# Retention heads: four more state slots, head-norm sums on TensorE, raw keys in the value buffers, and the query rotation moved behind the norm

### What is the reference?

```python
def mixer_retention(x, pos, s_ret, w_in, gn, w_out):
    q, k, v, g = split_cols(x @ w_in, RET_SIZES)
    qh = rope(heads(q, H_C), pos)
    kh = rope(heads(k, H_C), pos) * (DK_C ** -0.5)
    log_gamma = jnp.log1p(-jnp.exp2(-5.0 - jnp.arange(H_C, dtype=F32)))
    ...
    o, s_ret = chunk_gated_linear_attention(qh, kh, heads(v, H_C), log_g, s_ret)
    o = merge(headnorm(o, gn)) * jax.nn.silu(g)
    return o @ w_out, s_ret
```

### What does the change do?

- States of samples 4 to 7 get slots of their own: `rS1` in the memory of the mixed output's high and low parts (blocks 0 to 3 of `hid`), for the last head `rS1_last` in the buffers of raw and rotated queries and keys and of cos and sin. They are loaded at the head's start (when the units before it are done), in the last head after the fifth score. ScalarE waits for the four stores out of `rS1` before it writes the mixed output.
- `old_states(1)` moves from (7, 2) to (6, 1); `own_tokens`, `place_old`, the last four `new_states`, `mean` and `variance` each move up by two to five quarters.
- The sums of the head norm: `mean` is 8 ones-matmuls over the four output blocks, accumulated in PSUM, and `variance` 8 over the four squares, two behind each of the quarters of unit 9. VectorE's and GpSimd's additions go.
- The keys' raw parts go to the value buffers `rv`, so the raw queries may stay in `rz`. VectorE rotates the queries after the copy of key part 0 and the low half behind it, ahead of the copy of key part 1; it rotates the keys after the first two additions of the output projection.

The diff, cut to its core:

```diff
+    second_at = [spare - 4 * T * 4, spare - 4 * T * 4 + 16 * P * 2, spare + 4 * T * 4, spare + 4 * T * 4 + 16 * P * 2]
+    rS1 = [sb(f"rS1_{b}", [2, 4 * P], where=second_at[b]) for b in range(4)]
+    last_at = [free, free + (2 + 2) * T * 4, free + (2 + 2) * T * 4 + 32 * P, at[0] - 2 * T * 4]
+    rS1_last = [sb(f"rS1_last_{b}", [2, 4 * P], where=last_at[b]) for b in range(4)]
+    def state(b, last_head):
+        return rS0[:, b, :, :] if b < 4 else (rS1_last if last_head else rS1)[b - 4][:, :, :]
...
             def mean():
-                pe.wait_ge(S("rsummed"), count("rsummed", R(3, 3)))
+                pe.wait_ge(S("ro_out"), count("ro_out", R(5, 5)))
                 pe.wait_ge(S("rstate_out"), count("rstate_out", R(2, 2)))
+                for vb in range(4):
+                    for a in range(2):
+                        last = nc.tensor.matmul(ps[:, 4 + a, 0:TH], lhsT=ones[:, :],
+                                                rhs=ro[:, vb, a * TH:(a + 1) * TH],
+                                                start=(vb == 0), stop=(vb == 3))
+                last.then_inc(S("rmean"), 1)
+
+            def variance(vb):
+                if vb == 0:
+                    pe.wait_ge(S("rcent"), count("rcent", R(4, 4)))
+                pe.wait_ge(S("rsq"), count("rsq", R(vb + 1, 4)))
                 for a in range(2):
-                    last = nc.tensor.matmul(ps[:, 4 + a, 0:TH], lhsT=ones[:, :], rhs=sqsum[:, a * TH:(a + 1) * TH],
-                                            start=True, stop=True)
+                    last = nc.tensor.matmul(ps[:, 4 + a, 0:TH], lhsT=ones[:, :], rhs=sq[:, vb % 2, a * TH:(a + 1) * TH],
+                                            start=(vb == 0), stop=(vb == 3))
+                last.then_inc(S("rvar" if vb == 3 else "rsq_read"), 1)
...
-                (6, 0): [lambda: prompt_state(0)], (6, 2): [lambda: prompt_state(1)],
-                (7, 2): [lambda: old_states(1)], (7, 3): [own_tokens, lambda: place_old(0)],
-                (8, 0): [lambda: place_old(1)], (8, 1): [lambda: new_states(2, 0)],
-                (8, 2): [lambda: new_states(2, 1)], (8, 3): [lambda: new_states(3, 0)],
-                (9, 0): [lambda: new_states(3, 1), mean], (10, 1): [variance],
+                (6, 0): [lambda: prompt_state(0)], (6, 1): [lambda: old_states(1)],
+                (6, 2): [lambda: prompt_state(1)], (6, 3): [own_tokens, lambda: place_old(0)],
+                (7, 0): [lambda: place_old(1)], (7, 1): [lambda: new_states(2, 0)],
+                (7, 2): [lambda: new_states(2, 1)], (7, 3): [lambda: new_states(3, 0)],
+                (8, 0): [lambda: new_states(3, 1)], (8, 1): [mean], (9, 0): [lambda: variance(0)],
+                (9, 1): [lambda: variance(1)], (9, 2): [lambda: variance(2)], (9, 3): [lambda: variance(3)],
...
                 projection(n + 8, u + 8, between={
-                    0: [lambda: place_old(1), lambda: new_states(2, 0)],
-                    1: [lambda: new_states(2, 1), lambda: new_states(3, 0)],
-                    2: [lambda: new_states(3, 1), mean], 5: [variance]})
+                    0: [lambda: new_states(3, 1)], 1: [mean], 4: [lambda: variance(0), lambda: variance(1)],
+                    5: [lambda: variance(2), lambda: variance(3)]})
...
+            if not last_head:
+                act.wait_ge(S("rS1_out"), count("rS1_out", R(64, 64)))
+            if not last_head:
+                step(10)
             for vb in range(4):
                 act.wait_ge(S("rmix"), count("rmix", R(vb + 1, 4)))
                 nc.scalar.activation(hid[0][:, vb, :], ro[:, vb, :], ACT.Copy).then_inc(S("rmixh"), 1)
             if not last_head:
-                step(10)
                 step(11)
...
             tail[2]()
-            rotate(rq, "rot_q0", 1, 1)
             split(n + 4)
-            dve.wait_ge(S("rot_q0"), count("rot_q0", R(1, 1)))
-            dve.wait_ge(S("rot_q1"), count("rot_q1", R(1, 1)))
-            scaled(rz[:, 0, :], u + 2)
+            tail[3]()
+            scaled(rv[:, 0, :], u + 2)
             split(n + 5)
-            scaled(rz[:, 1, :], u + 3)
-            rotate(rk, "rot_k0", 2, 3)
+            rotate(u, R, rz, rq, "rot_q0", 1, 1)
+            scaled(rv[:, 1, :], u + 3)
...
-                for q, kk in ((), ((0, 0), (0, 1), (1, 0)), ((1, 1),), ())[gb]:
+                for q, kk in ((), ((0, 0), (0, 1), (1, 0)), ((1, 1),), ((2, 0), (2, 1)))[gb]:
...
             queries_keys(n + 8, u + 8, lambda k, per: R(k + per, per), 
-                         [lambda: (summed(), new_states(2, 0), new_states(2, 1)),
-                          lambda: (new_states(3, 0), new_states(3, 1), centred(), gated()), normed])
+                         [lambda: (new_states(3, 0), new_states(3, 1), centred()), gated, normed,
+                          lambda: dve.wait_ge(S("rgate"), count("rgate", R(4, 4)))])
+            turned = lambda: rotate(u + 8, lambda k, per: R(k + per, per), rv, rk, "rot_k0", 2, 3)
             if before_last:
+                turned()
                 return
             for m in range(NB):
+                if m == 2:
+                    turned()
...
+            def second_states():
+                reached = early(pool, count("unit", u))
+                pool.wait_ge(S("ones"), 1)
+                pool.wait_ge(S("unit"), reached)
+                for b in range(4, NBAT):
+                    if last_head and b == 5:
+                        pool.wait_ge(S("rscores"), count("rscores", R(5, 5)))
+                        pool.wait_ge(S("qd"), count("qd", R(1, 1)))
+                    pool.dma_start(state(b, last_head), d["s_ret"][Lin(BATCHES[b], NBAT, i).value()]).then_inc(S("rS1_in"), 16)
```

More of the change, by code:

```diff
@@ L841, in old_states @@
                     pe.wait_ge(S("rnew"), count("rnew", R(8, 16)))
+                if r:
+                    pe.wait_ge(S("rS1_in"), count("rS1_in", Lin(64, 64, i)))
                 for j in range(4):
-                    pe.wait_ge(S(f"rS0_in{j}"), count(f"rS0_in{j}", Lin(16 * (r + 1), 32, i)))
+                    if not r:
+                        pe.wait_ge(S(f"rS0_in{j}"), count(f"rS0_in{j}", Lin(16, 16, i)))
                 for kk in range(2):
@@ L847, in old_states @@
                         last = nc.tensor.matmul(ps[32 * j:32 * j + 32, 7, :], lhsT=qd[:, kk, LS * b:LS * b + 32],
-                                                rhs=rS0[:, j, kk, :], start=(kk == 0), stop=(kk == 1))
+                                                rhs=state(4 * r + j, last_head)[:, kk, :], start=(kk == 0), stop=(kk == 1))
                 last.then_inc(S("rold"), 1)
@@ L1463, in retention_head @@
                 .then_inc(S("ro_out"), 1)
+            step(7)
+            silu(3)
             step(8)
@@ L2078, in lb_at, with rotate @@
             return bounds[:, 0, i, :]
[L2080 to L2091 removed]
+        def rotate(u, R, src, dst, done, first, k):
+            dve.wait_ge(S(f"taken{(u + k).mod(2)}"), count(f"taken{(u + k).mod(2)}", (u + k).div(2) + 1))
+            if done == "rot_k0":
+                dve.wait_ge(S("rot_q0"), count("rot_q0", R(1, 1)))
+            nc.vector.tensor_tensor(dst[:, 0, :], src[:, 0, :], cosT[:, :], ALU.mult)
+            nc.vector.tensor_tensor(rtd[:, :], src[:, 1, :], sinT[:, :], ALU.mult).then_inc(S("rot_a"), 1)
+            dve.wait_ge(S("rot_a"), count("rot_a", R(first, 2)))
+            nc.vector.tensor_tensor(dst[:, 0, :], dst[:, 0, :], rtd[:, :], ALU.subtract).then_inc(S(done), 1)
+        def queries_keys(n, u, R, norm_steps=None):
+            tail = norm_steps or [lambda: None] * 4
             tail[0]()
@@ L2546, in retention_head, with next_states @@
                 .then_inc(S("kdm"), 1)
-            def reload(b):
-                reached = early(pool, count(f"rS_out{b % 4}", Lin(16 * (b // 4 + 1), 32, i)))
+            if last_head:
+                second_states()
+            def next_states(b):
+                reached = early(pool, count(f"rS_out{b}", R(16, 16)))
                 pool.wait_ge(S("ones"), 1)
-                pool.wait_ge(S(f"rS_out{b % 4}"), reached)
-                ahead = Lin(BATCHES[(b + 4) % NBAT] + (b + 4) // NBAT * NBAT, NBAT, i)
-                pool.dma_start(rS0[:, b % 4, :, :], d["s_ret"][ahead.value()])\
-                    .then_inc(S(f"rS0_in{b % 4}"), 16)
+                pool.wait_ge(S(f"rS_out{b}"), reached)
+                pool.dma_start(rS0[:, b, :, :], d["s_ret"][Lin(BATCHES[b] + NBAT, NBAT, i).value()])\
+                    .then_inc(S(f"rS0_in{b}"), 16)
             def store_prompt():
@@ L2567, in retention_head @@
                 for b in (2 * q, 2 * q + 1):
-                    pool.dma_start(out["ret_s"][Lin(BATCHES[b], NBAT, i).value()], rS0[:, b % 4, :, :])\
-                        .then_inc(S(f"rS_out{b % 4}"), 16)
+                    pool.dma_start(out["ret_s"][Lin(BATCHES[b], NBAT, i).value()], state(b, last_head))\
+                        .then_inc(S(f"rS_out{b}" if b < 4 else "rS1_out"), 16)
```

(15 more changed lines are left out.)

64 lines of the change are left out of this document (24 added, 40 removed).

### Where does the old version spend its time?

One profiled execution on the slowest core, in us unless ns is written; L12 is line 12 of the kernel. 1 busy time (PEld: TensorE's weight loads), 2 busy tenths in 40 slices (PEclk: granted clock), 3 DMA queues, 4 the chain that ended last, 5 costly groups with the idle time before them and its releaser, 6 DMA issues. The chain is left out here.

```text
span 2933.9 us, 52054 instructions
## 1 busy us (share of the span) xinstructions
PE 2690.8 (92%) x19034; PEld 2544.1 (87%) x19034; DVE 1950.6 (66%) x2888; ACT 1255.2 (43%) x2279; POOL 1435.9 (49%) x1469
## 2 busy tenths in 40 slices
PE   7899999899888999998899999789897979899997
PEld 7899998788788999998899998586786869899996
DVE  8877767765658787648877863352626247877765
ACT  4565543222134556544565552122122224565552
POOL 4677735442326777515687741120303115677731
PEclk9999999999989999999999999999898989999998
DMA  3223321121112332321233332422324232223321
GB/s 124 80 87 103 91 100 59 59 72 48 42 58 72 95 92 88 103 86 60 76 95 97 92 106 83 156 66 108 112 80 141 73 107 71 77 88 104 92 91 54
DMA packets 109059, 255.92 MB, mean 87 GB/s; under 512 B 12496, under 2 KB 37216, under 8 KB 108816
## 3 DMA queue, kind: packets, MB, share of 16 engines
q1 hardware_dynamic: 96192, 206.73, 22.3%
q0 software_dynamic: 12624, 45.98, 4.4%
HBM read 227.88 MB, written 24.77 MB: 86 GB/s over the span
## 5 line engine op out<-in xcount | busy, mean ns | idle before, releaser
L1809 DVE TENSOR_TENSOR wl<-ps,wh 128x512 fp32r<-128x512 f32 (+1 forms) x480 | 303.8, 633 | 151.2 <-ACT ps L1249 84.4
L1574 DVE TENSOR_TENSOR wl<-raw,wh 128x1024 fp32r<-128x1024 f32 x169 | 224.7, 1329 | 218.3 <-ACT wh L1087 217.7
L960 PE MATMUL ps<-ff_x_high,wh 128*128 128x288 f32 x1152 | 342.1, 297 | 4.7 <-DVE ff_c L1837 3.6
L960 PE MATMUL ps<-ff_x_low,wh 128*128 128x288 f32 x1152 | 341.3, 296 | 0.0
L960 PE MATMUL ps<-ff_x_high,wl 128*128 128x288 f32 x1152 | 340.4, 295 | 0.0
L578 PE MATMUL ps<-xh,wh 128*128 128x288 f32 x1248 | 300.4, 323 | 32.3 <-DVE xl L1596 19.2
L1087 ACT ACTIVATE wh<-raw 128x1024 fp32r<-128x1024 f32 x169 | 178.1, 1054 | 317.4 <-PE ps L556 189.9
L1249 ACT ACTIVATE ps<-ff_w_sums 128x512 f32<-128x512 f32 (+1 forms) x352 | 190.9, 551 | 274.6 <-POOL ff_w_sums L2489 267.2
L960 PE MATMUL ps<-ff_x_high,ff_more_high 128*128 128x288 f32 x864 | 257.6, 298 | 24.6 <-DVE ff_hidden L1846 10.3
L578 PEld LDWEIGHTS ps<-xh,wh 128*128 128x128 f32 x1248 | 207.2, 196 | 80.7 <-issue 59.0
L578 PE MATMUL ps<-xh,wl 128*128 128x288 f32 x1248 | 274.2, 302 | 0.0
(11 more groups left out here) (337 smaller groups left out, 7510.9 us busy)
## 6 DMA issues: line engine op xcount, KB each, us to landing
raw<-in_w SPq DMA_DIRECT2D x169, 512.0 KB, 3.5
raw<-in_w SPq DMA_DIRECT2D x288, 256.0 KB, 2.6
raw<-in_w SPq DMA_DIRECT2D x192, 192.0 KB, 2.3
rS<-in_s_ret POOLq DMA_DIRECT2D x32, 512.0 KB, 6.3
out_ret_s<-rS POOLq DMA_DIRECT2D x32, 512.0 KB, 3.7
x<-in_xT SPq DMA_DIRECT2D x8, 288.0 KB, 6.0
out_yT<-x SPq DMA_DIRECT2D x8, 288.0 KB, 2.2
S<-in_s_hgrn POOLq DMA_DIRECT2D x4, 512.0 KB, 3.6
```

What stands on the lines that cost most here:

```text
L960: last = nc.tensor.matmul(bank(w, q), lhsT=slot(w, q, wt)[:, t], rhs=rhs, start=(k == 0 and (wt, r) == (0, 0) and q in (1, 5, 2)), stop=(k ...
L1574: nc.vector.tensor_tensor(wl[:, n.mod(2), :], raw[:, n.mod(NRAW), :], wh[:, n.mod(2), :], ALU.subtract)\
L1809: nc.vector.tensor_tensor(slot(w, q, 1)[:, c], src[:, c], slot(w, q, 0)[:, c], ALU.subtract)\
```

### How fast was the old version?

| | us |
|---|---|
| median of 3 runs (2933.3 to 2936.47) | 2936.27 |
| the profiled execution's own time | 2935.47 |
| its span in the profile | 2933.9 |
| TensorE matmuls busy in the span | 2690.8 (92%) |
| VectorE / GpSimd / ScalarE busy | 1950.6 / 1435.9 / 1255.2 |

### What was predicted before the run?

TensorE, busy nine tenths of the span, was taken as the bound, so only its stops and slowed clock could be won back. Gains of 93.3 less losses of 42.3 gave 51.0 us off 2935.5: 2885 us, range 2872 to 2904.

### Faster or slower?

Faster: a run takes 1.6% less time than it did.

The changed kernel takes 2891.9 us (median of 4 runs, 2889.75 to 2893.71) against 2935.86 for the kernel before in the runs beside it: ratio 0.984 with a 95% interval of 0.983 to 0.985, 44 us faster. The forecast was 2885 with a range of 2872 to 2904. The profiled execution took 2892.44 us.

A forecast was written before the change was run, and what follows sets the result against it.

The forecast's parts named there:

- Idle time: TensorE's waits for sample states (24.3 us), GpSimd's sum of squares (21.8) and VectorE freeing bank pairs (16.6) go: 62.7 us.
- the half units: Output projection, heads 0 and 1: the second half unit waits 2.4 us for the copy of key part 1, 4.8 together.
- head 3's keys: Between heads 2 and 3: TensorE waits 6.8 us for rotated keys inside the next unit, 9.6 lost with the low clock.
- the phase's start: Start of the retention phase: query rotation behind the last low half adds 2.3 us to a 4.2 us wait for keys.
- the last head: Its three smaller waits, 9.3 us, become 5.3: about 1.8 before half unit 6 and 3.5 before the second projection.
- Ones-matmuls: Head norm sums: 12 more matmuls a head at 0.48 us, 23.0 us lost in exchange for 21.8 us of waiting.
- The clock: Low TensorE clock behind gaps: 6.8 us in each of heads 0 to 2, 6.2 in the last; 26.6 us gone.
- The query rotation: VectorE, behind the head norm: part 0 is copied in time; waits of 5.2 to 5.9 us before the projection go.
- A: Rival: query rotation meets GpSimd's subtractions and takes 5.8 us, not 2.3, in heads 0 and 1; 2894 us, chance 0.20.
- B: Rival: the new state loads land behind unit 6, so the wait for states stays with its clock; 2918 us, chance 0.04.
- C: Rival: ScalarE waits for four state stores before its high half after unit 10; 2951 us at 42 us to land, chance 0.03.
- E: The end of a head's unit 11 on TensorE, the last full unit; subtractions were forecast to end 1.4 to 3.0 us later.

The follow-up runs named there:

- the second: The profile of a repeat of the changed kernel with nothing edited: 2890.61 us.
- the run with additions: Against the changed kernel, the mean's sum over blocks by VectorE additions and the variance's by GpSimd additions again, not ones-matmuls: 2880.46 us.
- The run with the rotation ahead: Against the changed kernel, VectorE's query rotation put ahead of the copy of key part 0 again: 2890.14 us.

### Why was the prediction right, and where not?

The forecast of 2885 was 6 to 7 us too low. In the first profile the phase fell 3.1 us short of the 51.0 that were forecast and began 4.8 later; in the second it fell short by 8.7. Of that, 1 to 2 us are idle time and the rest is clock.

- **Idle time.** The prediction took 62.7 + 4.0 us of idle time away and put 0.9 + 4.8 + 6.8 + 2.3 back: 51.9 net. Measured: 50.7 and 49.9 in the two profiles. Gap by gap: the half units 2.83 for 2.4, head 3's keys 7.63 for 6.8, the phase's start 6.35 for 4.2 + 2.3, the last head 1.61 and 3.36 for 1.8 and 3.5, the first variance 0.3 once instead of three times.
- **Ones-matmuls.** 0.48 us each was right to the hundredth for the variance (the records of two lie 0.96 us further apart than the quarter of 1.59 between them); the mean's eight took 4.04, 0.505 each. Taking them out again lowered TensorE's busy time by 17 to 22 us, clock included, for the 23.0 predicted.
- **The clock, the term that was mis-sized.** "26.6, all gone with the gaps" less the 1.7 and 2.8 that come back left 22.1 us. Measured, as 23.0 of matmuls less the rise of busy time (2.8 and 7.6): 20 and 15. The price of a drop behind a gap of 2.4 to 2.8, half of 1.7 each time, has no fixed counterpart: behind that gap the 6 us had a clock of 0.72 and 1.00 in the first profile and 0.72 and 0.50 in the second, that is a loss of 1.7 and 0, then 1.7 and 3.0 us. The first pair sums to the forecast's 1.7, but by a drop and none, which is luck; the second costs 3.0 more. Where the other 2 to 4 us went is not shown. The clock behind the gap at the phase's start was not counted; it was 0.58 over 6 us before (1784.37 to 1790.37), 0.75 and 0.53 after.
- **The cause of one gain.** "The 21.8 us of waiting for GpSimd go in exchange" for the ones-matmuls: in the run with additions 16.3 of the 21.8 are gone without them, by the own slots alone. The total did not suffer, since both sides of the exchange were in the sum, but the prediction saw a part that pays for itself where there was a loss of 10 us. The gap in the earlier trace rows names GpSimd's addition; what GpSimd itself had waited for was one view further, and was not read.
- **The query rotation.** By the prediction's own terms this part was nearly a draw (16.6 us of waits and the clock behind them against 4.8 + 1.7 + 9.6 + 2.3). The run with the rotation ahead fits that: no difference.
- **Rivals.** A: GpSimd's subtractions ended 1 us before the rotation began, and it took 2.2 us, so A did not come. B: no wait for states. C: no wait of ScalarE for a store; its room was not tried.

That A did not come is partly luck. The low half ahead of the rotation, also an instruction with two SBUF tiles as inputs, met the subtractions and took 2.50 us, where the prediction has 1.28. By its own times the two had to meet: the low half from E + 1.06 on, the subtractions to E + 1.4 or later. The 1.2 us more held the rotation back until the subtractions had ended. The rows of the change, head 1:

```profile
2068.27 7.19 POOL L2611 TENSOR_TENSOR hid_low<-ro,hid_high 128x576 fp32r<-128x576 f32 x4 [2.92 <-ACT hid_high L1497]
...
2074.05 2.50 DVE L1591 TENSOR_TENSOR wl<-raw,wh 128x1024 fp32r<-128x1024 f32 x1 [1.99 <-ACT wh L1100]
2076.47 0.75 DVE L2102 TENSOR_TENSOR rq<-rz,cosT 128x576 f32<-128x576 f32 x1
```

### What carries over to other kernels?

When an engine is named as what ended a wait, read what that engine itself had waited for: here 6.3 us of a slow sum were a queue that stood behind a transfer. Two parts of one change can be cures for the same wait, and then the dearer one is a loss, which only a run with one of them undone shows. And moving work from before one consumer to before another gained nothing, twice; it paid where it landed in time that something else covers, which has to be looked up for each place apart.

### What did the runs show of the hardware?

One gap of TensorE of 2.82 to 2.83 us, at the same two places of the same program, was followed by anything from a full clock to 0.50 over 6 us. With that, two executions of one program differed by 5.6 us in the phase while their idle time differed by 0.8. And the place of three small VectorE instructions on SBUF tiles decided between 2.2 and 5.8 us, by whether GpSimd rotated keys beside them. A low half took 1.23 us alone and 2.50 beside GpSimd's subtractions.
